# Page keys and scores of layer two in another order, with a later closing product of the residual's squares and a later store of the second memory

**Trace summary.** One profiled execution on the slowest core, in us unless ns is written; L12 is line 12 of the kernel. 1 busy time (PEld: TensorE's weight loads), 2 busy tenths in 40 slices (PEclk: granted clock), 3 DMA queues, 4 the chain that ended last, 5 costly groups with the idle time before them and its releaser, 6 DMA issues.

```text
span 936.9 us, 14929 instructions; the slowest of 8 cores (911.2 to 936.9 us)
## 1 busy us (share of the span) xinstructions
PE 892.0 (95%) x6338; PEld 741.8 (79%) x6338; DVE 395.8 (42%) x674; ACT 333.2 (36%) x610; POOL 283.5 (30%) x249
## 2 busy tenths in 40 slices
PE   4899999999899999999999999999999997999997
PEld 3689768888599999999999999999996775333332
DVE  5866041136545644421344421344654778113330
ACT  4764143357434433322333322333532424111110
POOL 0006224223044444444444444444440102000000
PEclk9978888889799999999999999999999899989999
DMA  9869111121012322222222222222465866999994
GB/s 280 280 171 286 47 45 62 41 73 64 1 61 94 117 91 91 91 90 91 91 91 90 91 91 91 90 69 68 135 228 171 270 163 192 306 312 308 301 296 132
DMA packets 84468, 132.58 MB, mean 141 GB/s; under 512 B 3725, under 2 KB 52801, under 8 KB 81838
## 3 DMA queue, kind: packets, MB, share of 16 engines
q1 hardware_dynamic: 81570, 114.62, 39.0%
q0 software_dynamic: 2832, 17.00, 6.0%
HBM read 127.61 MB, written 4.03 MB: 140 GB/s over the span
## 4 chain that ended last, share of the span: by engine, by line
PE 83%; DVE 6%; DMA 4%; ACT 4%; issue 1%; SPq 0%; ACTq 0%; DVEq 0%
PE PS L572 52%; PE PS L957 7%; PE PS L609 6%; PE PS L966 3%; PE PS L596 2%; DMA E<-w_ffn_down 2%; DMA wring<-w_in_gla 1%; PE PS L529 1%; PE PS L538 1%; PE PS L1149 1%; DMA wring<-w_mem_kv 1%; DVE xT L2196 1%; DVE prod L2195 1%; PE PS L884 1%; DVE parts_r L1791 1%
## 5 line engine op out<-in xcount | busy, mean ns | idle before, releaser
L572 PE MATMUL PS<-hh_r,parts_r 128*128 128x258 f32 x2048 | 385.4, 288 | 2.1 <-ACT E L1310 1.2
L2435 POOL TENSOR_TENSOR parts_r<-wring,parts_r 128x512 fp32r<-128x512 f32 (+1 forms) x188 | 246.1, 1312 | 410.5 <-ACT parts_r L1310 410.5
L572 PEld LDWEIGHTS PS<-hh_r,parts_r 128*128 128x128 f32 x2048 | 327.1, 194 | 6.7 <-issue 1.9
L572 PE MATMUL PS<-hl_r,parts_r 128*128 128x258 f32 x1024 | 273.8, 287 | 0.0
L1310 ACT ACTIVATE parts_r<-wring 128x512 fp32r<-128x512 f32 (+1 forms) x232 | 142.3, 622 | 315.6 <-PE PS L572 286.3
L572 PEld LDWEIGHTS PS<-hl_r,parts_r 128*128 128x128 f32 x1024 | 199.2, 195 | 0.5 <-issue 0.5
L572 PE MATMUL PS<-E_r,parts_r 128*128 128x258 f32 x1056 | 129.5, 284 | 0.7 <-DVE E_r L2139 0.7
L572 PEld LDWEIGHTS PS<-E_r,parts_r 128*128 128x128 f32 x1056 | 127.9, 189 | 1.1 <-DVE E_r L2139 0.9
L2104 DVE TENSOR_TENSOR xT<-xT,PS 128x516 f32<-128x516 f32 x32 | 22.2, 692 | 109.8 <-PE PS L572 109.8
L609 PE MATMUL PS<-parts_r,E_r 128*128 128x512 f32 x160 | 47.7, 430 | 13.7 <-DVE parts_r L1791 13.7
L2164 DVE TENSOR_TENSOR scr<-scr,rstd 128x516 f32<-128x516 f32 x22 | 29.9, 1360 | 68.0 <-ACT scr L1612 68.0
(11 more groups left out here) (412 smaller groups left out, 1046.4 us busy)
## 6 DMA issues: line engine op xcount, KB each, us to landing
wring<-w_ffn_up SPq DMA_DIRECT2D x26, 1024.0 KB, 5.1
wring<-w_ffn_down SPq DMA_DIRECT2D x12, 1024.0 KB, 5.1
wring<-w_mem_kv SPq DMA_DIRECT2D x8, 1024.0 KB, 15.3
wring<-w_in_gla SPq DMA_DIRECT2D x8, 1024.0 KB, 10.9
wring<-w_out SPq DMA_DIRECT2D x8, 1024.0 KB, 6.0
wring<-w_in_sb SPq DMA_DIRECT2D x7, 1024.0 KB, 5.2
E<-w_ffn_up SPq DMA_DIRECT2D x6, 1024.0 KB, 17.2
wring<-w_ffn_down SPq DMA_DIRECT2D x4, 768.0 KB, 4.3
```

What stands on the lines that cost most here:

```text
L572: last = mm(PS[:, banks[c], 0:w], part(n, a, 512)[:, P * k:P * k + P], x[:, kk, o:o + w], start=(q == 0 and k == 0 and a == 0 and x is src ...
L2435: gp.tensor_tensor(part_as(n, 1, src, w), src, part_as(n, 0, src, w), ALU.subtract).then_inc(wlo_ok, 1)
```

**Old kernel.**

| what | before |
|---|---|
| median of three runs | 937.42 us (934.05 to 941.56) |
| the profiled execution: its own time, its span | 938.67 us, 936.9 us |
| PE busy, PEld busy | 892.0 us (95%), 741.8 us (79%) |
| DVE busy, ACT busy, POOL busy | 395.8 us (42%), 333.2 us (36%), 283.5 us (30%) |
| span of the fastest and the slowest core | 911.2 us (granted clock 0.988), 936.9 us (0.948) |

**Reference program.**

```python
def stick_breaking(q, k, v, bias, q_pos0):
    ...
    z = jnp.einsum('bqhd,bkhd->bhqk', q, k) * scale + bias_f
    log_fail = jnp.where(mask, jax.nn.log_sigmoid(-z), 0.0)
    after = lax.cumsum(log_fail, axis=3, reverse=True) - log_fail
    w = jnp.where(mask, jnp.exp(jax.nn.log_sigmoid(z) + after), 0.0)
    outs.append(jnp.einsum('bhqk,bkhd->bqhd', w, v))

def mem_kv(mem, g_norm, w_kv, k_norm):
    kv = rmsnorm(mem, g_norm) @ w_kv
    mk = rmsnorm(kv[..., :MEM_WIDTH].reshape(B, N, MEM_HEADS, MEM_HEAD_DIM), k_norm)
    mv = kv[..., MEM_WIDTH:].reshape(B, N, MEM_HEADS, MEM_HEAD_DIM)
    return mk, mv

# per layer: h = rmsnorm(x, norm_mix[i]), then the mixer's input product, mem_kv, attention, w_o, FFN
```

**Change tried.** Layer one's opening: the key transposes of the second memory come ahead of the closing product of the squares, which moves from piece 8 to piece 9; ScalarE squares before the key norm, takes the memory's values a piece earlier, forms the reciprocal norm a piece later, and splits the input in another distribution over the pieces; the second memory's store is issued one panel later. Layer two: the memory half of the queries is transposed after key piece two; the scores of key blocks 0 and 1 are begun for three of four head pairs before the last key piece is copied; page chunk 3 comes ahead of the second softplus, and chunks 4 and 6 are cut in two around suffix steps.

```diff
--- before.py
+++ after.py
@@ -134,7 +134,7 @@
 
 def split_with(i):
 
-    return {7: (6, 7)}.get(i, (i - 1,) if 1 <= i < 7 else ())
+    return {2: (0,), 3: (1,), 4: (2,), 5: (3, 4), 6: (5,), 7: (6, 7)}.get(i, ())
 
 
 class Steps:
@@ -702,9 +702,10 @@
             def after_memory_piece():
                 p = cursor.pos
                 if p == 8:
+                    mem_keys(1, (B4, B6))
+                if p == 9:
                     norm_total(("mix", 0), [B5, B7], rstd[:, 0, :])
                     norm_step(("mix", 0), [B5, B7], KD - 1, KD, cuts(FULL))
-                    mem_keys(1, (B4, B6))
                 cursor.pos += 1
 
             def mem_kv(l):
@@ -1007,6 +1008,8 @@
                 for i in (2, 3):
                     pe.wait_ge(kf, i - 1)
                     fm_piece(key_piece(i), (2 * (i % 2), 2 * (i % 2) + 1), (hh, hl), midway=query_rows if i == 2 else query_norm)
+                    if i == 2:
+                        query_half(1, B5, "mqT")
 
             def queries_own():
                 B4.take(pe, "qo")
@@ -1025,13 +1028,16 @@
                 B7.put(pe, "qb1")
                 mm(PS[:, 7, :], pair[:, 2:3].to_broadcast((P, P)), qrow_e, start=True, stop=True).then_inc(B7.full, 1)
                 B4.read(pe, "qo")
-                for half, B, name in ((0, B4, "qT"), (1, B5, "mqT")):
-                    B.put(pe, name)
-                    row_transposes(B.b, HALO, OWN, qrow, 4, half)
-                    for j in range(4):
-                        last = mm(corners(PS[:, B.b, OWN * j:OWN * j + 2 * OQ]), qrow_e[:, P * j:P * j + P],
-                                  pair[:, 4 * half:4 * half + 4], start=True, stop=True)
-                    last.then_inc(B.full, 1)
+                query_half(0, B4, "qT")
+
+            def query_half(half, B, name):
+
+                B.put(pe, name)
+                row_transposes(B.b, HALO, OWN, qrow, 4, half)
+                for j in range(4):
+                    last = mm(corners(PS[:, B.b, OWN * j:OWN * j + 2 * OQ]), qrow_e[:, P * j:P * j + P],
+                              pair[:, 4 * half:4 * half + 4], start=True, stop=True)
+                last.then_inc(B.full, 1)
 
             def query_norm():
                 pe.wait_ge(msq_ok, 1)
@@ -1070,20 +1076,26 @@
 
             def sb_scores():
 
-                pe.wait_ge(kf, 4)
-                for kc in range(TT):
-                    both = [BK[kc], BK[4 + kc]]
-                    for b in range(2):
-                        both[b].put(pe, ("sbz", b, kc))
-                    for i in range(4):
+                def score(kc, b, i):
+                    B, r = BK[4 * b + kc], SBD * b
+                    return mm(PS[:, B.b, OQ * i:OQ * i + OQ], kT[r:r + SBD, i, P * kc:P * kc + P], qmT[r:r + SBD, i, 0:OQ],
+                              start=True, stop=True)
+
+                pe.wait_ge(kf, 3)
+                B4.read(pe, "qT")
+                for kcs in ((0, 1), (2,), (3,)):
+                    if kcs[0]:
+                        pe.wait_ge(kf, 4)
+                    for kc in kcs:
                         for b in range(2):
-                            if kc == i == b == 0:
-                                B4.read(pe, "qT")
-                            r = SBD * b
-                            last = mm(PS[:, both[b].b, OQ * i:OQ * i + OQ], kT[r:r + SBD, i, P * kc:P * kc + P], qmT[r:r + SBD, i, 0:OQ],
-                                      start=True, stop=True)
-                            if i == 3:
-                                last.then_inc(both[b].full, 1)
+                            BK[4 * b + kc].put(pe, ("sbz", b, kc))
+                        for i in range(3):
+                            for b in range(2):
+                                score(kc, b, i)
+                    pe.wait_ge(kf, 4)
+                    for kc in kcs:
+                        for b in range(2):
+                            score(kc, b, 3).then_inc(BK[4 * b + kc].full, 1)
 
             def sb_suffix(b, kc):
 
@@ -1406,12 +1418,12 @@
                     steps.link(fn(s_mem, s_mem, ACT.Ln, scale=1.0 / D, bias=eps[:, 0:1]))
                     fn(s_mem, s_mem, ACT.Exp, scale=-0.5).then_inc(rstd_ok, 1)
                     act.wait_ge(rstd_ok, 1)
-                if p == 5:
-                    key_norms(1)
                 if 4 <= p < 8:
                     act.wait_ge(xa_in if p < 6 else xb_in, 16)
                     for k in X_SQUARES[p - 4]:
                         square(xT[:, k, :], TOK)
+                if p == 5:
+                    key_norms(1)
 
             first_gla = [0]
 
@@ -1457,10 +1469,10 @@
                             mem_keys_values(1, 0, i + 8)
                     else:
                         if i == 0:
+                            keys_out(1, B4)
+                            mem_keys_values(1, 0, 7)
+                        if i == 1:
                             rstd_of(("mix", 0), D, [B5, B7], cuts(FULL))
-                            keys_out(1, B4)
-                        if i == 1:
-                            mem_keys_values(1, 0, 7)
                         if i:
                             hi_split(0, FULL, split_with(i))
                         mem_keys_values(0, 8, i)
@@ -1652,10 +1664,10 @@
                 rows = lambda b: PS[:, b, 0:4 * OWN].rearrange("p (j n) -> p j n", j=4)
                 B4.get(act, "qT")
                 copy(qmT[:, 0:4, :], rows(4)).then_inc(B4.free, 1)
+                ahead(G_K + 2)
                 B5.get(act, "mqT")
                 fn(mtmp, PS[:, 5, 0:4 * OWN], ACT.Square).then_inc(msq_ok, 1)
                 copy(qmT[:, 4:8, :], rows(5)).then_inc(B5.free, 1)
-                ahead(G_K + 2)
                 key_out(2)
                 B5.get(act, "mss")
                 tables(LNEXP)
@@ -2184,18 +2196,24 @@
 
 
 
-            def paged_chunk(c):
+            def chunk_products(c):
 
                 if c == 0:
                     B7.read(dve, "qb1")
                     dve.wait_ge(tail_st, 112)
                 keys = chunk[c % 4].rearrange("p (t n) -> p t n", t=CT)
-                products = prod[:, :, :]
                 dve.wait_ge(c_in[c % 4], 16 * (c // 4 + 1))
-                link(tt(products, keys, qb.rearrange("p (a n) -> p a n", a=1).to_broadcast((P, CT, 512)), ALU.mult))
+                link(tt(prod[:, :, :], keys, qb.rearrange("p (a n) -> p a n", a=1).to_broadcast((P, CT, 512)), ALU.mult))
+
+            def chunk_scores(c):
+
                 v.tensor_reduce(zsS[:, 0, :, CT * c:CT * c + CT].rearrange("p h t -> p t h"),
-                                products.rearrange("p t (h d) -> p t h d", h=SBH), AX.X, ALU.add).then_inc(zs_ok, 1)
+                                prod[:, :, :].rearrange("p t (h d) -> p t h d", h=SBH), AX.X, ALU.add).then_inc(zs_ok, 1)
                 dve.wait_ge(zs_ok, c + 1)
+
+            def paged_chunk(c):
+                chunk_products(c)
+                chunk_scores(c)
 
             blocks = lambda ap: ap.rearrange("p (k h n) -> p k h n", k=TT, h=4)
 
@@ -2253,19 +2271,21 @@
                 lows(g_v)
                 B5.read(dve, "mss")
                 stt(qmT[:, 4:8, :], qmT[:, 4:8, :], c_qn(1), mtmp.rearrange("p (j n) -> p j n", j=4), ALU.mult, ALU.mult).then_inc(mn_ok, 1)
+                paged_chunk(3)
                 softplus(1)
-                paged_chunk(3)
                 lows(g_v + 1)
+                chunk_products(4)
                 suffix_out(0, 3)
-                paged_chunk(4)
+                chunk_scores(4)
                 suffix_out(0, 2)
                 suffix_out(1, 3)
                 paged_chunk(5)
                 suffix_out(0, 1)
                 suffix_out(1, 2)
-                paged_chunk(6)
+                chunk_products(6)
                 suffix_out(0, 0)
                 suffix_out(1, 1)
+                chunk_scores(6)
                 suffix_out(1, 0)
 
             def attention_own():
@@ -2577,7 +2597,7 @@
             sp.dma_start(xT[:, KD // 2:KD, :], I["x_t"][:, KD // 2:KD, :]).then_inc(xb_in, 16)
             for g in range(SLOTS, NPANELS):
                 panel(g)
-                if g == IN0 + 3:
+                if g == IN0 + 4:
 
                     B4.read(sp, ("mk", 1, 0))
                     B6.read(sp, ("mk", 1, 1))
```

**Effect.** Run time went down by 3.5%.

| | before | after |
|---|---|---|
| median of five runs | 941.56 us (934.05 to 957.2) | 929.25 us (909.02 to 946.86) |
| ratio | | 0.9651, interval 0.9599 to 0.9702 |
| profiled execution, its span | 938.67 us, 936.9 us | 909.02 us, 907.3 us |
| spans of its eight cores | 911.2 to 936.9 us | 901.6 to 907.3 us |
| their mean granted clocks | 0.948 to 0.988 | 0.987 to 0.992 |

What follows compares the result with a forecast made beforehand. TensorE, busy for 95% of the span, was taken as the bound, so only its idle time could be gained. 3.0 + 1.2 + 2.8 = 7.0 us, less 1.0, took 937.4 to 931.4 us; range 925 to 938 us.

Steps and rivals of the forecast that it cites:

- the 7.0 us that the forecast summed up: Whole change: 3.0 us in the opening, 1.2 us at layer two's scores and 2.8 us at its suffix products.
- the 6.0 it kept: Whole change: the 7.0 us sum less 1.0 us for waits that reappear, taken from 937.4 us.
- Gain: about 3.0 us: First layer's opening: key transposes and a further memory piece fill TensorE's 3.0 us wait for VectorE's sum of squares.
- the forecast's other side: Opening: later squares product delays input splits, first projection waits several us; with softplus held up, about 940 us; slower by over 1%: 0.06.
- The 1.0 us taken off for waits that reappear: Whole change: deduction from the 7.0 us sum for waits expected to come back.
- Gain: about 1.2 us: Layer two's scores: half the score products no longer need the last key block and fill the 1.2 us wait.
- I count 2.8: Layer two's suffix products: page chunk three in VectorE's idle stretch removes 2.8 us of 3.4 us of waits.
- The shift carries through to the end.: Behind layer two's suffix products: page values and streamed weights start when that chain ends, so its gain lasts.
- The store: Opening: the second memory's store moves behind one more weight panel, which can be issued sooner; no size of its own.

**Why the prediction was wrong.**

**The main cause is TensorE's granted clock, not the waits.** The fast executions went from 934 us and more to 909 to 912 us; the waits account for some 6.5 us of that, and the rest goes with the clock, as the numbers below show. Both places that the change touches are places at which the clock of the kernel before fell, and behind each of them it could stay low for a long time. The forecast priced the waits by their length and took the clock as given. The page's clock row stood in front of it with 8 in six slices of the opening and was used for nothing.

How the measured gain is made up, in order of size (a core counts as undisturbed where its mean granted clock is 0.965 or more; one long stretch at 0.81 gives about 0.95):

- *Long stretches at 0.81.* Each lasts 159 to 163 us in the profiles, wherever it begins. One begins in the opening, mostly at 41 or 55 us, and costs a core 13 us (633.2 us against 620.0 from the first projection to layer two on two cores of one execution). Another begins in layer two and costs 18 to 22 us (155 to 159 us for the last stage against 137). Of the 32 executions of before whose cores are on record, 31 had at least two such cores, and they took 935 us and more; the one without took 922.8. The executions that set the time of the kernel after, 909 to 912 us, had none. Side by side on one chip 72 of 88 core executions of before were disturbed, 16 of 48 after. Cores 0 and 1, 2 and 3, and so on always had it together, so cores don't count singly; but by whole executions too, in 21 of 24 of before on that chip some core had a mean clock under 0.935, in none of after's six. In after's first measurement two of six executions did, at 946 us, so rarer is not never.
- *Each half of the change bears on its own stretch.* With only TensorE's 3.0 us of idle time filled by idle products, and nothing moved, the median fell by 28.0 us (929.73 against 957.74) and in more executions by 19.1 us (937.51 against 956.57); all ten of its executions took 921 to 942 us, where 21 of 24 of before on that chip took 953 us or more, and none of 16 profiled cores had the opening's stretch. With layer two's part alone the median fell by 24.6 us; the opening's stretch was there on six of eight profiled cores, and layer two's on none. Over all profiles, the opening's stretch was on 16 of 32 cores with the 3.0 us wait and on 8 of 56 without it, and layer two's on 8 of 40 cores with the old order there (all in two of five profiles) and on none of 48 with the new.
- *The kernel itself, long stretches left out.* Side by side on one chip, undisturbed cores took 914.0 us before (16 core executions) and 903.5 us after (32): 10.5 us, 1.1%. (Over all chips it is 917.1 against 903.8 us, but 38 of before's 90 are from a chip on which the kernel after was not run.) Part of this is clock again, the short falls: a core's span times its mean granted clock, an estimate of its time at full clock, has medians of 901.0 us before and 894.6 after side by side, and over all sets of executions of 900.3 to 902.0 us before and 894.4 to 894.6 after. So some 6.5 us are waits and order, and that is what should be compared with the 7.0 us that the forecast summed up and the 6.0 it kept: on the waits alone it was right in total, and its parts were off in both directions.

Step by step:

**"Gain: about 3.0 us" in the opening,** by filling the wait for the sum of squares. The wait was filled, but 1.2 us of it came back as a wait for the second memory's keys and 1.1 us as a longer wait on the input's low parts, which is the forecast's other side (the first projection waiting on late splits) in small. So the term of 3.0 us was worth 0.7 us by the waits (3.0 - 1.2 - 1.1) and 1.6 us by the stage: the one core of before that neither fell nor waited for its panel reached the first projection at 67.1 us, the cores of after at 64.5 to 66.3, median 65.5. The 1.0 us taken off for waits that reappear was too little there. The other cores of before reached it at 70.9 to 74.6 us, and what they lost is what the forecast left out. Behind the wait the clock fell to 0.50 on 7 of 8 cores, for 3.4 us on some and for 6.8 on others, which is 1.7 to 3.4 us of lost work; and a second wait, 1.9 to 3.5 us for the first projection's panel near 70 us, was on five cores. The forecast read the waits of the slowest core alone. That core was already slowed to 0.81 and so late that its panel was in time. With this second wait gone too, the opening's part alone brought the span times mean clock from 900.7 to 897.9 us, 2.8 us: near the 3.0, but made up otherwise.

**"Gain: about 1.2 us" for the scores begun early.** Right in its mechanism, with two errors: the stage took 2.7 us less, of which 1.5 us are the clock (a core of the old order that happened not to fall took 29.3 us instead of 30.8), and 1.2 us are left; but a wait of 0.8 us came back behind the scores, and the next stage is 0.5 us longer than on old-order cores without a fall (21.3 against 20.8), so about 0.7 us were kept. And it is not half of the score products that no longer need the last key piece but 12 of 32: two key blocks, three of four head pairs, two heads each.

**"I count 2.8" for the page chunk moved into VectorE's idle stretch.** Right in mechanism: the suffix products' waits went from 3.4 to 0.5 us, which is 2.9; the stage up to the page values went from 35.1 to 31.2 us on core 6, at full clock in both, which is 3.9. Missing was again the clock: the stage between scores and suffix products took 23.6 us with the fall at 740 us, 20.8 on old-order cores without it, 21.3 after.

**"The shift carries through to the end."** It did; the last stage, which runs at a DMA share of 0.9 and more, took 135 to 141 us on the undisturbed cores before and 136 to 138 us after.

**The store.** The forecast let it sit within the opening's 3.0 us. With the store alone put back the undisturbed cores took 905.9 us, 2 us more than the kernel after on other chips, and no wait came back. Its move seems all but redundant once the closing product is later; with that product early it does matter: there the wait for the panel was 0.4 us on all cores with the late store, and 0.8 to 3.5 us on six of eight with the early one.

**The range.** 925 to 938 us held the forecast's own uncertainty of a few waits. Against it stood a clock that moved single executions of one kernel from 923 to 1025 us. The three runs of before, 934 to 942 us, looked steady; the clocks of their cores are not on record, but every execution of before on record at such times had slowed cores, and the one without took 923 us.

**What is not settled.** With the closing product alone put back into the kernel after, the wait and the fall at 45 us returned, but the long stretch hardly did (2 of 32 core executions disturbed, on a chip where before itself had 18 of 56), and with the store put back or the query transposes back together it appeared on four and two cores with no wait in front of it. So the standstill is no necessary condition and no sufficient one. That its removal makes the stretch rarer rests on the counts above, from one chip with the wait filled; how it does so was not found. Nor is it known how much a chip's own readiness for the stretch counts: before had 146 of 192 core executions disturbed on one chip and 18 of 56 on another. Nor was it tried which of the earlier scores and the earlier chunk took away the second fall of layer two.

**What to carry to other kernels.**

Read the granted clock beside every wait, and on every core, before a wait is priced: a stop of 3 us in a busy TensorE stream was worth more by what the clock did around it than by its own length, and the slowest core's list of waits hid one of 2 to 3.5 us that five others had. A stop that can't be avoided can be filled with idle products, which on the one chip tried gained 19 to 28 us in the median without moving anything; the undisturbed cores gained nothing. Where eight cores run, compare kernels on one chip by the cores whose mean clock is undisturbed, 914.0 against 903.5 us here, and by how often the others occur; the time of a few executions mixes the two. The span times the mean granted clock of such cores was steadier still; its medians stayed within 2 us for the same kernel over all sets of executions.

**What the runs showed of the hardware.**

The fall to the lower level (granted clock 0.50, 1.2 GHz) came between the last microsecond of the 3.0 us wait and 1.3 us behind it on 23 of 32 profiled cores of the kernels that have the wait, and on none of the 56 of those that have it filled or moved. The other nine, one of them in before, had the same wait and did not fall. The falls lasted 3.4 us on 19 of the 23 cores and 6.8 us on four. The Trainium skill, in "TensorE: Matmul & The Clock Gate", Part 1, says that the array's clock is halved after idle time; the traces agree in the level, 0.50, on 23 of 32 cores.

The level 0.81 was not expected. It always took both cores of a pair (0 and 1, 2 and 3, 4 and 5, 6 and 7): in none of the 77 executions whose cores are on record was only one core of a pair disturbed. It began at 41 to 56 us, at 80 us on one pair and at 23 us on another, or behind the second fall in layer two at 733 to 750 us, and each of the 32 stretches in the profiles was over after 159 to 163 us, with only falls to 0.50 in between. In the profile of before it began on cores 0 and 1 at 41 us, ahead of the wait. The same section of the Trainium skill names a peak-current limit that takes a whole die of four cores to 13/16 of the clock and holds it while the load lasts.
The block of narrow and small products in layer two brought the clock down with no wait in front of it: TensorE was busy for all of 700 to 720 us in before, and the clock fell to 0.50 behind the block, on core 4 at 712 us and on core 0 at 724 us, for 3.4 us. It did so on 38 of 40 profiled cores with the block whole in the old order, and on seven of eight with the block put back into the kernel after. Set apart by 24 products of full width, the same work ran at 1.00 on all 40 cores that have it so.
